# An eight-core streaming-encoder block: halves of the first x block, earlier logits, a first choice from an 8x8 corner, window projections moved ahead, and another last norm

**Profiler page.** How to read it: one execution, slowest core, us unless ns; L and a number is a source line. 1 busy time by engine, 2 the same in 40 slices (tenths; PEclk the granted TensorE clock), 3 DMA queues, 4 the chain that set the end, 5 groups by cost and what they waited for, 6 DMA issues and landing times.

```text
span 582.5 us, 5613 instructions; the slowest of 8 cores (574.7 to 582.5 us)
## 1 busy us (share of the span) xinstructions
PE 448.8 (77%) x1798; PEld 166.5 (29%) x1798; DVE 345.2 (59%) x829; ACT 223.2 (38%) x589; POOL 151.4 (26%) x139
## 2 busy tenths in 40 slices
PE   3979999999797989988898793856746675566674
PEld 1433545446532334332324240310211130001111
DVE  0184267447649569877884587377456547644344
ACT  0224533113335654556565142533232422422223
POOL 0100111010422234333334142333343333323320
PEclk9988999999999899998899796755695586555568
DMA  8999991346799899999999999999999999999993
GB/s 235 317 321 315 309 348 66 126 163 236 269 324 332 268 321 337 331 336 326 328 342 352 336 340 328 326 349 339 338 337 339 328 345 340 345 339 331 335 348 130
DMA packets 26956, 177.29 MB, mean 304 GB/s; under 512 B 3952, under 2 KB 3952, under 8 KB 9136
## 3 DMA queue, kind: packets, MB, share of 16 engines
q0 software_dynamic: 18720, 134.23, 68.0%
q1 hardware_dynamic: 8208, 42.72, 21.9%
HBM read 176.41 MB, written 0.52 MB: 304 GB/s over the span
## 4 chain that ended last, share of the span: by engine, by line
DMA 38%; PE 32%; DVE 14%; ACT 10%; issue 3%; SPq 1%; POOL 0%; DVEq 0%; ACTq 0%; POOLq 0%
DMA pool<-peer_uv,rows 32%; PE ps L1533 9%; PE ps L1253 5%; PE ps L1493 4%; PE ps L1266 4%; DVE pool L687 4%; DMA lb<-hg_lb_logits 3%; DMA xblk<-xT 3%; PE ps L1465 2%; ACT diag L1057 1%; SPq L253 1%; ACT L1051 1%; ACT L1060 1%; ACT wts L1054 1%; PE ps L1280 1%
## 5 line engine op out<-in xcount | busy, mean ns | idle before, releaser
L1533 PE MATMUL ps<-pool,diag 128*64 128x512 f32 x360 | 128.3, 799 | 64.8 <-ACT diag L1057 64.6
L366 POOL DMA_INDIRECT pool<-peer_uv,rows x90 | 96.7, 1075 | 178.0 <-PE ps L1533 168.7
L1051 ACT ACTIVATE dots<-dots 128x1 f32<-128x1 f32 x128 | 25.8, 201 | 181.1 <-DVE pool L687 123.6
L687 DVE SCALAR_TENSOR_TENSOR pool<-pool,xblk 128x1024 f32<-128x1024 f32 x45 | 55.1, 1225 | 63.6 <-DMA pool<-peer_uv,rows 63.6
L1533 PE MATMUL ps<-wq_a,diag 128*64 128x512 f32 x152 | 56.5, 835 | 39.5 <-ACT diag L1057 39.3
L1253 PE MATMUL ps<-wzi,xblk 128*128 128x512 f32 x128 | 66.4, 661 | 11.5 <-DMA wzi<-w_z 10.1
L1533 PEld LDWEIGHTS ps<-pool,diag 128*64 128x64 f32 x360 | 22.7, 164 | 153.3 <-ACT diag L1057 139.9
L687 DVE SCALAR_TENSOR_TENSOR pool<-pool,local_mem 128x1024 f32<-128x1024 f32 x45 | 54.7, 1224 | 18.2 <-DMA pool<-peer_uv,rows 17.3
L366 POOL DMA_INDIRECT wq_a<-peer_uv,rows x35 | 39.7, 1133 | 96.9 <-PE ps L1533 83.8
L1266 PE MATMUL ps<-wzi,xblk 128*128 128x512 f32 x128 | 61.7, 618 | 0.0
L1057 ACT ACTIVATE diag<-tables,wts 128x64 f32<-128x64 f32 x128 | 44.5, 348 | 4.2
(11 more groups left out here) (251 smaller groups left out, 555.9 us busy)
## 6 DMA issues: line engine op xcount, KB each, us to landing
xblk<-xT SPq DMA_DIRECT2D x8, 512.0 KB, 7.9
wout<-x SPq DMA_DIRECT2D x8, 512.0 KB, 29.3
wout<-w_out SPq DMA_DIRECT2D x1, 4096.0 KB, 21.7
pool<-w_query SPq DMA_DIRECT2D x2, 2048.0 KB, 10.9
wzi<-w_query SPq DMA_DIRECT2D x2, 2048.0 KB, 15.0
wzi<-w_z SPq DMA_DIRECT2D x4, 512.0 KB, 9.9
wzi<-w_i SPq DMA_DIRECT2D x4, 512.0 KB, 15.3
pool<-w_q SPq DMA_DIRECT2D x1, 2048.0 KB, 26.4
```

Source lines behind the costliest of these rows:

```text
L366: pool.indirect_dma_start(rings[s % RING], None, a["peer_uv"], bass.IndirectOffsetOnAxis(ap=at, axis=0)).then_inc(uv_in[s % RING], 16)
L687: v.scalar_tensor_tensor(u[n % RING], u[n % RING], 1.0, h2[g], ALU.mult, ALU.mult, accum_out=dots[:, n:n + 1]).then_inc(S["dot"], 1)
L1051: s.step(f(dots[:, n:n + 1], dots[:, n:n + 1], ACT.Gelu))
L1533: done = mm(bank(B_ACC[g])[half * T:(half + 1) * T], diag[:, n % DIAGS], vr[n % RING][:, half * HW:(half + 1) * HW], start=(m == 0), stop= ...
```

**Timings so far.**

- median of 3 runs: 584.83 us (584.72 to 586.01)
- profiled execution: 584.34 us, span of the slowest core 582.5 us
- spans of the cores: 574.7 to 582.5 us, mean granted clock 0.815 to 0.836
- busy: PE / DVE / ACT / POOL: 448.8 / 345.2 / 223.2 / 151.4 us
- HBM read: 176.41 MB, of it 134.23 MB by the gathers; 304 GB/s over the span
- last-ended chain: DMA 38%, PE 32%, DVE 14%, ACT 10%
- DMA GB/s in slices 1 to 6, then 7 to 10, of 14.6 us: 235 317 321 315 309 348, then 66 126 163 236
- DMA GB/s in the last 19 full slices: 324 to 352

**Task.**

```python
def block(x):                                   # x: [1, 1024, 1024] float32
    h = rmsnorm(x, g1)
    q, f, i, gate, swq, swk, swv = split(h @ w_in)
    hg = hgrn2(q, f, i, gate, lb, norm_g)       # gated recurrence; lb from softmax(hg_lb_logits)
    sw = window_attention(swq, swk, swv, sinks) # own chunk and the one before
    x = x + concat(hg, sw) @ w_out
    h = rmsnorm(x, g2)
    qq = (h @ wq).reshape(T, 8, 256)            # 8 heads, two halves of 128
    s1, s2 = scores of the halves against 128 keys each
    v1, i1 = top_k(s1, 16); v2, i2 = top_k(s2, 16)
    sc, ci = top_k(v1[:, None] + v2[None, :], 16)     # of 256 sums
    rows = i1[ci // 16] * 128 + i2[ci % 16]
    y = sum over 8 * 16 rows of gelu(h . u[row]) * softmax(sc) * v[row]
    return rmsnorm(x + y, final_g)
```

**Patch.** The first x block is loaded in two halves, the first piece of z's weights between them, and TensorE starts on the first half. The logits of the bounds are queued ahead of i's weights, and the second x block goes between the halves of i's weights. Head 0's first eight rows are chosen from the 8x8 corner of the sums instead of from all 256; the full table is formed after their row numbers are out. The second window projection moves ahead of head 1's queries on TensorE; ScalarE writes the normed rows ahead of head 1's turned queries, and they have a buffer of their own. For the room, the keys share the memory of a queries' weight, their last quarter is loaded later, and the ring of diagonals goes from 6 to 4. At the end TensorE adds x of the second chunk into the accumulator at slot 116, ScalarE squares the accumulator itself, VectorE applies the gain before the root is there, and both engines scale one half each; the two halves of the output leave by two queues. The computation is the same.

```diff
--- before.py
+++ after.py
-DIAGS = 6
+DIAGS = 4
...
+        keys_early = 3 * 4 * NKEYS
+        local_mem = sb("local_mem", [P, keys_early + DC * HW])
+        skT = local_mem[:, 0:4 * 4 * NKEYS].rearrange("p (n k) -> p n k", k=NKEYS)
+        own_mem = local_mem[:, 4 * 4 * NKEYS:]
...
-        skT = sb("skT", [P, 2 * PH, NKEYS])
-        h2_a = local_mem[:, 0:D]
+        h2_a = sb("h2", [P, D])
         diag = sb("diag", [P, DIAGS, T])
         cand = sb("cand", [P, TOPK, TOPK])
+        cand8 = diag[:, DIAGS - 1].rearrange("p (m n) -> p m n", m=8)
...
-            x_block(0)
+            load(x2[:, XBUF[0], 0:HC], a["xT"][ORDER[0]][:, 0:HC], x_in[0])
             load(g1c[:], a["g1"], L["g1_in"])
-            projection_in(0, "z")
+            projection_in(0, "z", 0, 1)
+            load(x2[:, XBUF[0], HC:DC], a["xT"][ORDER[0]][:, HC:DC], L["x_late_in"])
+            projection_in(0, "z", 1, 4)
             squares_input(0)
-            x_block(1)
-            projection_in(1, "i")
             for k in range(2):
                 load(lb2[:, k, :], row(a["hg_lb_logits"][k], HW), L["lb_in"])
+            projection_in(1, "i", 0, 2)
+            x_block(1)
+            projection_in(1, "i", 2, 4)
...
-            load(skT[:], a["subkeysT"], L["sk_in"])
+            load(skT[:, 0:12], a["subkeysT"][:, 0:12], L["sk_in"])
             sp.wait_ge(S["ss"], BLOCKS)
             load(wout[:], a["w_out"], L["wout_in"])
-            queries_in(2, 0, 2)
+            queries_in(2, 0, 1)
...
-            queries_in(2, 2, DC)
+            queries_in(2, 1, DC)
...
+            sp.wait_ge(S["q_ps"], 3)
+            load(skT[:, 12:16], a["subkeysT"][:, 12:16], L["sk3_in"])
...
+            sp.wait_ge(S["fin"], 2)
+            sp.wait_ge(S["fin_b"], 1)
+            sp.dma_start(a["out"][T:, 0:HW], xs[1][0:T, :]).then_inc(L["out_sem"], 16)
...
+            def second_chunk_finish():
+
+                dve.wait_ge(S["xsq"], 4)
+                v.tensor_tensor(xs[1], bank(B_ACC[1]), gf, ALU.mult)
+                mean, root, tmp = (xstat[:, m, 3:4] for m in range(3))
+                dve.wait_ge(S["xpr"], 4)
+                s.step(v.tensor_scalar(mean, bank(B_Y[1])[:, 0:1], 1.0 / D, EPS, ALU.mult, ALU.add))
+                dve.sem_inc(S["xms"], 1)
+                dve.wait_ge(S["xrs"], 2)
+                inverse_root(nc, s, root, mean, tmp)
+                dve.sem_inc(S["xroot"], 1)
+                v.tensor_scalar(xs[1][:, 0:HW // 2], xs[1][:, 0:HW // 2], root, None, ALU.mult).then_inc(S["fin"], 1)
...
+                first_of = cand8.rearrange("p m n -> p (m n)")
+                s.step(v.tensor_tensor(cand8, v12[:, 0, 0:8].unsqueeze(2).broadcast_to([P, 8, 8]),
+                                       v12[:, 1, 0:8].unsqueeze(1).broadcast_to([P, 8, 8]), ALU.add))
+                s.step(v.max(best[:, 0:8], first_of))
+                v.tensor_copy(i12f[:, :, 0:8], i12[:, :, 0:8])
+                s.step(v.max_index(besti[:, 0:8], best[:, 0:8], first_of))
+                v.tensor_scalar(c12[:, 0, 0:8], besti[:, 0:8], 3, None, ALU.logical_shift_right)
+                s.step(v.tensor_scalar(c12[:, 1, 0:8], besti[:, 0:8], 7, None, ALU.bitwise_and))
+                s.step(v.tensor_copy(c12f[:, :, 0:8], c12[:, :, 0:8]))
+                of8 = onehot[:, :, 0:8, 0:8]
+                s.step(v.tensor_tensor(of8, c12f[:, :, 0:8].unsqueeze(3).broadcast_to([P, 2, 8, 8]),
+                                       iota[:, 0:8].unsqueeze(1).unsqueeze(1).broadcast_to([P, 2, 8, 8]), ALU.is_equal))
+                s.step(v.tensor_tensor(of8, of8, i12f[:, :, 0:8].unsqueeze(2).broadcast_to([P, 2, 8, 8]), ALU.mult))
+                s.step(v.reduce_sum(e12[:, :, 0:8], of8, AX_X))
+                locate(0, 0, 8, 5)
                 s.until([s.mark(v.match_replace(rest[:, n, 0:NKEYS], vals[:, 0:8], src, NEG)) for n, (src, vals, _) in enumerate(keys)][-1])
-                for n in range(2, 6):
+                for n in (2, 3):
                     choose(0, n)
-                sums_of = cand[:].rearrange("p m n -> p (m n)")
-                s.step(v.max_index(besti[:, 0:8], best[:, 0:8], sums_of))
-                for n in range(6):
-                    locate(0, 0, 8, n)
-                s.step(v.match_replace(rest[:, 0, :], best[:, 0:8], sums_of, NEG))
+                v.tensor_copy(i12f[:], i12[:])
+                v.match_replace(cand[:].rearrange("p m n -> p (m n)")[:, 0:64], best[:, 0:8], first_of, NEG)
+                sums = rest[:, 0, :].rearrange("p (m n) -> p m n", m=TOPK)
+                s.step(v.tensor_tensor(sums, v12[:, 0, :].unsqueeze(2).broadcast_to([P, TOPK, TOPK]),
+                                       v12[:, 1, :].unsqueeze(1).broadcast_to([P, TOPK, TOPK]), ALU.add))
+                s.step(v.tensor_copy(sums[:, 0:8, 0:8], cand[:].rearrange("p m n -> p (m n)")[:, 0:64].rearrange("p (m n) -> p m n", m=8)))
...
+            def last_squares():
+                act.wait_ge(S["vd"], NHK)
+                f(st_flat, bank(B_ACC[1]), ACT.Square, accum_out=sumsq[:, 3:4]).then_inc(S["xsq"], 1)
+
+            def last_scaled():
+                act.wait_ge(S["xroot"], 4)
+                right = xs[1][:, HW // 2:HW]
+                s.step(f(right, right, ACT.Copy, scale=xstat[:, 1, 3:4]))
+                act.sem_inc(S["fin_b"], 1)
+                act.wait_ge(S["fin"], 2)
+                nc.scalar.dma_start(a["out"][T:, HW:D], xs[1][T:, :]).then_inc(L["out_sem"], 16)
...
-                if g == 0:
-                    act.wait_ge(S["q_ps"], 3)
...
+            normed_rows(0)
             peer_turned(1)
+            gate_exps(0)
             peer_scores(1)
-            normed_rows(0)
+            slot(0)
             peer_queries(2)
-            gate_exps(0)
             window_scaled(1)
-            slot(0)
+            slot(1)
             peer_turned(2)
-            slots(1, 4)
+            slots(2, 4)
...
+                    if n == 0 and c % HC == 0:
+                        pe.wait_ge(S["xg"], c // HC + 1)
...
+            def last_halves_summed():
+                pe.wait_ge(S["xsq"], 4)
+                mm(bank(B_Y[1])[:, 0:1], pair[:], sumsq[:, 3:4], start=True, stop=True).then_inc(S["xpr"], 1)
+
+            def x_joined():
+                for half in range(2):
+                    mm(bank(B_ACC[1])[half * T:(half + 1) * T], ident[:, half * T:(half + 1) * T], xs[1], start=False, stop=False)
...
+            window_projected(1)
             peer_queries(1)
             normed_rows(0)
             peer_turned(1)
+            forgets(4, 0, 1)
             peer_scores(1)
             peer_queries(2)
-            window_projected(1)
             slot(0)
             peer_turned(2)
-            forgets(4, 0, 2)
+            forgets(4, 1, 2)
...
-            slots(107, NHK - 7)
+            slots(107, 116)
+            x_joined()
+            slots(116, NHK - 7)
```

More of the change, by code:

```diff
@@ L165, in build @@
         ez, rz, ff, acc, ffo, kk, vp, kd = (gates_mem[:, n * HW:(n + 1) * HW] for n in range(DC))
[L166 to L169, removed]
+        keys_early = 3 * 4 * NKEYS
+        local_mem = sb("local_mem", [P, keys_early + DC * HW])
+        skT = local_mem[:, 0:4 * 4 * NKEYS].rearrange("p (n k) -> p n k", k=NKEYS)
+        own_mem = local_mem[:, 4 * 4 * NKEYS:]
+        kdo, vo = (own_mem[:, n * HW:(n + 1) * HW] for n in range(2))
+        qT, kT, qb, attn = (own_mem[:, 2 * HW + n * HG * T:2 * HW + (n + 1) * HG * T].rearrange("p (h t) -> p h t", h=HG) for n in range(4))
+        swq, kvn_mem = (own_mem[:, 4 * HW + n * 2 * P:4 * HW + (n + 1) * 2 * P] for n in range(2))
         kvn = kvn_mem.rearrange("p (n d) -> p n d", n=2)
-        dec, pick = (local_mem[:, D + 5 * HW + n * (LEVELS + 1) * T:D + 5 * HW + (n + 1) * (LEVELS + 1) * T].rearrange("p (n t) -> p n t", t=T) for n in range(2))
+        dec, pick = (own_mem[:, 5 * HW + n * (LEVELS + 1) * T:5 * HW + (n + 1) * (LEVELS + 1) * T].rearrange("p (n t) -> p n t", t=T) for n in range(2))
         ke = pick[:, 0:LEVELS]
@@ L211, in build @@
         wq_a = wq_a_mem[:].rearrange("p (c n) -> p c n", c=DC)
-        wq_b, wq_c = (m[:, 0:DC * HW].rearrange("p (c n) -> p c n", c=DC) for m in (gates_mem, local_mem))
+        wq_b, wq_c = (m.rearrange("p (c n) -> p c n", c=DC) for m in (gates_mem[:], local_mem[:, keys_early:]))
         wq_of = [wq_a, wq_b, wq_c, w_gate, w_gate, wzi[:, 0], wzi[:, 1], w_gate]
@@ L219, in build @@
         xs = [xs_a[:], rz]
-        h2 = [h2_a, x2[:, 0].rearrange("p c t -> p (c t)")]
+        h2 = [h2_a[:], x2[:, 0].rearrange("p c t -> p (c t)")]
         gf = ez
@@ L234, in build @@
         OWN = slice(T, P)
-        L = {n: sem(n) for n in ("g1_in wz0_in wz1_in wz2_in wz3_in wi0_in wi1_in wi2_in wi3_in lb_in q_in gate_in swq_in swkv_in tables_in sink_in alibi_in "
-                                 "wout_in dup_in g2_in xs_in gf_in iota_in sk_in out_sem").split()}
```

(66 more changed lines are left out.)

**Outcome.** The edit saved 0.65% of the run time.

The kernel after the change takes 582.61 us (median of 9 runs), the kernel before 586.01 us in the same comparison; the ratio is 0.9935 with a 95% interval of 0.9916 to 0.9954, so 3.8 us less (2.7 to 4.9). The ratio compares fast runs alone: it leaves out one run of 596.63 us, in which one half of the chip had a lower granted clock. The profiled execution took 582.61 us with spans of 574.1 to 580.6 us.

The account below looks back on a forecast made before the run. The prediction took the load queue to bound the front, the gathers' start and slot 0 the middle, then DMA's rate, and a chain the end. 0 + 3 + 1 = 4 us less gave 580.8 us, between 577.5 and 583.8.

Parts of the forecast that it names:

- the mechanism that the prediction named: Middle: TensorE's 3.15 us of idle before slot 0 closes, so slot 0 comes about 3 us sooner.
- slot 0 on every core: Middle: slot 0 on TensorE and all behind it come about 3 us sooner.
- The front: 0 us: Front: first keys end about 7 us sooner, but the load queue keeps order and bytes and swallows it: 0 us.
- a longer idle of TensorE would lower the clock at the front: Front risk: halved clock in window projection and third block's z, about 3 us; with middle gain lost, 585 us.
- Gathers 1 and 4: Middle: gather 1 goes about 3 us sooner than 145.8 us, gather 4 some 8 us sooner than 155.2 us.
- DMA's rate keeps the 3 us: After the middle: gathers run at DMA's rate to the end, which keeps the 3 us gained at slot 0.
- The last norm: 1 us forecast: End: add of x leaves the chain, final multiply shrinks to about 0.3 us, root delayed some 0.3 us: about 1 us less.
- 0 + 3 + 1: The forecast's sum: front 0 us, middle 3 us, end 1 us, together 4 us less.

Follow-up runs that it names:

- The middle alone: Corner choice, window projection ahead, earlier normed rows, shared memory and ring of 4 diagonals on the kernel before, old load order and last norm: ratio 0.9954.
- four kernels of each load order: Traced kernels at the usual clock, grouped by load order, old or new; third x block asked for at 46.3 us (new) and 46.4 us (old).
- The four kernels with the new order: Traced kernels at the usual clock with window projection and normed rows ahead; last gather 416.6 us after gather 0, against 418.9 us for four with the old order.
- A pair of kernels: On the kernel before: the middle of the change without the 8x8 corner choice, ratio 0.9941, and the corner choice alone, ratio 0.9975; intervals don't part them.

**Why the prediction was right, and where a step of it missed.**

**The main cause.** The change took 3.8 us off (ratio 0.9935, 0.9916 to 0.9954), where 4 us less was forecast. Most of it comes from the new order ahead of slot 0 on TensorE and ScalarE: the second window projection ahead of head 1's queries and the normed rows ahead of head 1's turned ones. With all of the middle part and nothing else the kernel took 2.7 us less (ratio 0.9954, 0.9939 to 0.9970). With the 8x8 choice alone it took the same time (0.9997, 0.9980 to 1.0015). With the whole change, three gathers held back and the 8x8 choice taken out again, so that the new order, the new loads and the last norm were left, the ratio was 0.9927 (0.9906 to 0.9948). The two moves of the order were not tried apart. The rest is the last norm, 1.0 us in the traces.

**How the order pays.** Before, slot 0 waited 3.15 us with TensorE idle, as ScalarE could make its diagonal only after the window projection behind which it stood. After, TensorE comes to slot 0 without idling. Where nothing else disturbs, slot 0 starts 15.38 us after gather 0 instead of 17.75 us, and gather 7, whose buffer it frees, goes 16.7 us after it instead of 19.5 us. This is the mechanism that the prediction named, at 2.4 us instead of its 3 us. It has a second half that the prediction did not see. Behind the 3.15 us of idle the granted clock fell on six of the eight cores; on core 0 it went from 1.00 to 0.77 and 0.66 in the next two stretches of 3 us, between the full 2.4 GHz and the 1.2 GHz level, and four matmuls of z took 3.37 us instead of 1.98 us. After the change half of these four are already done ahead of slot 0, and the others run at 1.00. From the start of slot 0 to that of slot 1 it is 2.19 us on all eight cores now, and was 4.45 us in the mean (3.10 us on the two cores whose clock didn't fall). Gather 8 thus goes 2.5 us sooner after gather 0 even with the pauses told of below (21.6 us instead of 24.1 us), and 4.3 us sooner without them (19.8 us, three gathers held back).

**The step that missed: slot 0 on every core.** The prediction had slot 0 and all behind it 3 us sooner. In the profiled execution after, four of eight cores pause for 2 to 4.7 us just after the seventh gather: TensorE's matmuls for the normed rows stutter and ScalarE takes the next queries at 150.3 us (core 1) instead of 146.0 us (core 4, without the pause). In the mean of the eight cores slot 0 then starts 17.5 us after gather 0, which is 0.2 us sooner than before and not 3. That the total came out so near is in part luck: the faster way from slot 0 to slot 1 (gather 8 follows gather 7 by 2.74 us instead of 4.6 us) was not in the sum either. The middle alone had the pause on the other four cores. With gathers 4 to 6 held back by one more wait, so that gather 4 goes 11.9 us after gather 0 and not 6.4 us, the pause was on none of the eight. So an early burst of gathers has to do with the pause: it came with seven gathers within 9 us, and, in the middle part without the 8x8 choice, on four cores with seven within 12 us; with the seven spread over more than 14 us it was gone. What in the chip makes it is open: the rows show "issue" and "remote" as releasers. The Trainium skill, page "Runtime: NRT & Kernel Launch", section "Instruction fetch mechanics", says that each sequencer fetches its next block of instructions through a DMA queue of its own, in blocks of 16 KiB. The profile agrees on the blocks for one queue (queue 8, kind instruction: 14 packets, 0.23 MB; a second queue of that kind has 14 packets of 8 KB), but no run here shows that such a fetch was late, as the packets lie alike: one of 16 KB starts 10.6 to 11.9 us after gather 0 on the eight paused cores of the whole change and of the middle alone, and 9.7 to 11.7 us after it on their eight unpaused ones.

**The front: 0 us, as forecast, but not only by the queue.** The prediction let the load queue swallow the earlier logits, as the third x block would land when it does whenever it is asked for. In the mean of the cores the logits' work started 7.6 us sooner (19.8 us instead of 27.4 us) and the first keys came 7.1 us sooner, as forecast (7 us). With the new load order alone the third x block was ready at 64.4 us in the mean of the cores, against 64.2 us, and the ratio was 1.0021 (0.9999 to 1.0042). But most of the lead was gone before the queue could swallow it: i's weights, now behind the logits, let TensorE start on i's matmuls at 20.6 us instead of 19.3 us, and from there it had work without a long gap until the block was asked for, at 46.7 us instead of 47.4 us. Taken over four kernels of each load order, the block was asked for at 46.3 us with the new one and 46.4 us with the old, and landed at 64.2 and 63.8 us. The Trainium skill, page "DMA: Bandwidth & Descriptors", section "Queues, rings and completion order", says that each DMA engine consumes the descriptors of a ring in the ring's order. The trace agrees: on the slowest core of the kernel before the block of 0.5 MB took 17.1 us from the ask to its landing, where its own bytes need 1.7 us at the 315 GB/s of that stage, so it landed behind the loads asked for ahead of it. That a longer idle of TensorE would lower the clock at the front was put only as a risk. A lower clock is there (0.81 between 54 and 66 us on two cores after, 0.93 to 1.00 on the other six, where the kernel before had 1.00 on all), but no run ties it to the new loads: the 8x8 choice alone, with the old load order, had 0.81 on four cores in the same stretch, with TensorE busy nearly all the time. It didn't decide the time either, as gather 0 went at 137.4 and 138.1 us on those two cores, against 139.1 us in the mean.

**Gathers 1 and 4: right in time, worth nothing.** Gather 1 came 2.8 us and gather 4 8.5 us sooner after gather 0, as forecast (3 and 8 us). The prediction didn't count them, and was right not to: the 8x8 choice alone gave a ratio of 0.9997, and giving back 5.5 us of gather 4's lead cost nothing (0.9943, 0.9924 to 0.9961; on cores without a pause the last gather went 415.9 us after the first either way). A ring of seven stands still until slot 0 is done, however early its buffers were filled.

**"DMA's rate keeps the 3 us": half right.** The four kernels with the new order are ahead of the four with the old one, relative to gather 0, by 4.0 us at gather 8 and by 4.2 us at gather 52. Then the gathers come to wait for DMA (the first wait of that kind in the chain before begins at 303.4 us and is 17.9 us long). From gather 56 on 2.3 to 2.4 us are left, and these do stay to the end. So the step put more trust in the lead than it bore: not quite half of it is lost where DMA becomes the limit. That the DMA limit is what takes it is argued from the place where it happens, and not shown by a run.

**The last norm: 1 us forecast, 1.0 us measured.** From the last matmul to the end of the span it went from 7.47 to 6.49 us in the mean of the cores. The terms differ from the forecast: to the first output's issue it went from 4.22 to 3.40 us, 0.8 us less, as the last scaling takes 0.51 us on ScalarE's half and not the 0.3 us put down for it; the rest comes from the second output, which no longer stands behind the first on one queue and was not in the sum. Alone the part was timed at 0.9989 (0.9966 to 1.0012), too wide to show so little.

**What the sum owes to what.** Forecast 0 + 3 + 1, found 0 + 2.3 to 2.7 + 1.0. The forecast of 580.8 us started from 584.83 us; in the comparison with the change the kernel before took 586.01 us, which is why 582.61 us was measured with nearly the forecast gain.

**What to carry to other kernels.**

Before a ring of buffers is refilled earlier, look at what frees its first buffer: with seven buffers, only the end of the first slots counted, and earlier fills of the other buffers were worth nothing. An idle TensorE ahead of such a point can cost twice, by its own length and by the clock of the work behind it; here it did on six of eight cores. In a stage whose loads fill one queue, putting one load forward puts another back: the logits came 7.6 us sooner and i's matmuls 1.3 us later, and nothing was gained. Read the cost of an end part to the end of the span, as an output that is issued in two pieces has two issues. And read a profile after a change on every core: a pause on four of eight cores hid a mechanism that was working on the other four.

**What the runs showed of the hardware that was not expected.**

- Seven gathers of 1 MB issued within 9 us were followed by a pause of TensorE and ScalarE of 2 to 4.7 us on four of eight cores, in two kernels; in a third, with the seven within 12 us, ScalarE stood idle for up to 5.8 us ahead of the normed rows (1.7 us without the pause), again on four cores. With three of them held back by 5.5 us more it was on none.
- The sets of four were cores 0 to 3 in one execution and cores 4 to 7 in the two others, so that one die had it each time.
- After the same 3.15 us of idle on TensorE the granted clock fell on six of eight cores and stayed at 1.00 on two.
- A pair of kernels ran on a chip on which the granted clock was near 0.79 on most cores from end to end, and the kernel before took 605 us instead of 586 us. Parts worth under 1% could not be told apart there.
